# Second block's attention: another order at its entry, joined weight panels, queries and keys finished by VectorE from PSUM

**Trace summary.** The page is one execution under the profiler, slowest core; times in us unless marked ns, Lnnn a source line. Parts: engine busy times, 40 slices in busy tenths (PEclk is TensorE's granted clock), DMA queues, the critical chain, the costliest instruction groups (busy, mean ns, idle before and its releaser), DMA issues.

```text
span 3807.3 us, 42815 instructions
## 1 busy us (share of the span) xinstructions
PE 3660.5 (96%) x16568; PEld 2813.8 (74%) x16568; DVE 1777.2 (47%) x2205; ACT 1082.5 (28%) x1779; POOL 1402.4 (37%) x734
## 2 busy tenths in 40 slices
PE   6999999999999999999999999999899999999999
PEld 5667788887878666788887777877666678766667
DVE  4665123133145665113233145972665579245653
ACT  3334100102212334100101213133465321435542
POOL 2222344432356222344432256433323355233324
PEclk9999999999999999999999999999899999999999
DMA  4000111111134000111111123211101231111122
GB/s 156 28 23 31 53 50 47 44 53 34 36 103 138 28 28 28 47 53 48 47 50 34 39 75 108 101 39 38 34 28 32 81 123 45 33 34 34 33 71 91
DMA packets 74395, 209.25 MB, mean 55 GB/s; under 512 B 8192, under 2 KB 13312, under 8 KB 73728
## 3 DMA queue, kind: packets, MB, share of 16 engines
q1 hardware_dynamic: 53568, 159.08, 13.1%
q10 hardware_dynamic: 20672, 47.95, 3.5%
HBM read 186.02 MB, written 20.97 MB: 54 GB/s over the span
## 4 chain that ended last, share of the span: by engine, by line
PE 89%; DVE 7%; ACT 3%; issue 1%; DMA 0%; POOL 0%; SPq 0%; ACTq 0%; DVEq 0%; POOLq 0%
PE psA L498 45%; PE psT L479 18%; PE psA L479 7%; PE psA L1806 3%; PE psA L719 2%; PE psT L1873 2%; PE psT L1777 1%; PE psT L1782 1%; PE psT L767 1%; PE psT L1850 1%; PE psT L703 1%; PE psT L1847 1%; DVE Hlo L2301 1%; DVE b_negmax L1255 1%; DVE b_wk L2324 1%
## 5 line engine op out<-in xcount | busy, mean ns | idle before, releaser
L445 POOL TENSOR_TENSOR Whi<-stage,credit 128x1024 fp32r<-128x1024 f32 (+2 forms) x364 | 602.4, 1655 | 2357.2 <-PE psA L498 1196.7
L448 POOL TENSOR_TENSOR Wlo<-stage,Whi 128x1024 fp32r<-128x1024 f32 (+2 forms) x364 | 799.7, 2197 | 28.5
L498 PE MATMUL psA<-Hhi,Whi 128*128 128x512 f32 x2240 | 701.0, 394 | 0.4 <-DVE b_ypad L2314 0.4
L498 PE MATMUL psA<-Hlo,Whi 128*128 128x512 f32 x2240 | 690.2, 389 | 0.0
L498 PE MATMUL psA<-Hhi,Wlo 128*128 128x512 f32 x2240 | 689.7, 389 | 0.0
L498 PEld LDWEIGHTS psA<-Hhi,Whi 128*128 128x128 f32 x2240 | 419.2, 188 | 99.6 <-issue 14.6
L498 PEld LDWEIGHTS psA<-Hlo,Whi 128*128 128x128 f32 x2240 | 420.4, 188 | 88.3
L498 PEld LDWEIGHTS psA<-Hhi,Wlo 128*128 128x128 f32 x2240 | 420.4, 188 | 87.9
L479 PE MATMUL psT<-Hhi,Whi 128*128 128x512 f32 x1024 | 426.9, 417 | 41.0 <-DVE b_wk L1278 26.1
L479 PE MATMUL psT<-Hhi,Wlo 128*128 128x512 f32 x1024 | 409.4, 400 | 0.0
L479 PE MATMUL psT<-Hlo,Whi 128*128 128x512 f32 x1024 | 409.4, 400 | 0.0
(11 more groups left out here) (313 smaller groups left out, 4866.7 us busy)
## 6 DMA issues: line engine op xcount, KB each, us to landing
stage<-in_w SPq DMA_DIRECT2D x232, 512.0 KB, 3.3
stage<-in_w SPq DMA_DIRECT2D x68, 256.0 KB, 2.6
xs<-X ACTq DMA_DIRECT2D x8, 2048.0 KB, 8.4
stage<-in_w SPq DMA_DIRECT2D x32, 384.0 KB, 3.1
b_wk<-xs ACTq DMA_DIRECT2D x36, 256.0 KB, 4.9
rope<-in_ropes ACTq DMA_DIRECT2D x4, 1024.0 KB, 4.8
stage<-in_w SPq DMA_DIRECT2D x32, 128.0 KB, 2.1
X<-xs ACTq DMA_DIRECT2D x8, 512.0 KB, 7.3
```

The lines of the kernel that those rows point to most:

```text
L445: pool.tensor_tensor(Whi[:, b, 0:n], stage[:, b, 0:n], credit[:, 0:1].broadcast_to([P, n]), ALU.add).then_inc(s.w_hi, 1)
L448: pool.tensor_tensor(Wlo[:, b, 0:n], stage[:, b, 0:n], Whi[:, b, 0:n].bitcast(F32), ALU.subtract).then_inc(s.w_split, 1)
L498: mm = pe.matmul(dst[h], w[:, cols], r[k][:, h * HALF:(h + 1) * HALF], start=first and k == order[0] and r is rhi and w is whi, stop=last ...
```

**Timings so far.**

| | before |
|---|---|
| time, median of 3 runs | 3807.68 us (3806.63 to 3811.74) |
| profiled execution: its own time, its span | 3809.13 us, 3807.3 us |
| TensorE busy, granted clock | 3660.5 us (96%), 0.988 |
| VectorE, ScalarE, GpSimd busy | 1777.2, 1082.5, 1402.4 us (47%, 28%, 37%) |
| chain that ended last | PE 89%, DVE 7%, ACT 3%, issue 1% |

**Task.**

```python
def _mla_branch(c_q, c_kv, k_rope, q_norm_g, w_uq, kv_norm_g, w_ukv, qk_q_g, qk_k_g, cos, sin):
    q = (_rms_norm(c_q, q_norm_g) @ w_uq).reshape(B, S, 8, 96)             # c_q: 768 wide
    kv = (_rms_norm(c_kv, kv_norm_g) @ w_ukv).reshape(B, S, 8, 64 + 64)    # c_kv: 256 wide
    k_nope, v = kv[..., :64], kv[..., 64:]
    k = jnp.concatenate([k_nope, broadcast(k_rope)], axis=-1)              # 64 + 32
    q, k = _rms_norm(q, qk_q_g), _rms_norm(k, qk_k_g)                      # per head
    q = concat(q[..., :64], _apply_rope(q[..., 64:], cos, sin))
    k = concat(k[..., :64], _apply_rope(k[..., 64:], cos, sin))
    return _causal_attention(q, k, v)                                      # scale 96 ** -0.5

def _layer(x, ...):
    (a, a_glu, z_conv, c_q, c_kv, k_rope, z_mla, u_sg, v_sg, z_sg) = split(_rms_norm(x) @ w_in)
    y_conv = _conv_branch(a, a_glu, ...) * silu(z_conv)
    y_mla = _mla_branch(c_q, c_kv, k_rope, ...) * silu(z_mla)
    y_sg = _sgu_branch(u_sg, v_sg, ...) * silu(z_sg)
    y = concat(_rms_norm(y_conv), _rms_norm(y_mla), _rms_norm(y_sg))
    return x + y @ w_out
```

**Change tried.** Seven things in the second block change together. (1) The scaling of the convolution and gating branches by their norm roots is done in place, ahead of the latent's scaling, where it stood after the latent's last split and wrote to `X`; queries and keys now lie in `X` in turn. (2) The rotary key's halves are exchanged by a shuffle on VectorE, ahead of the scaling of the last two latent tiles; TensorE's product with a swap matrix is gone. (3) The prelude computes the second query piece ahead of the first sums. (4) The `q` and `kv` panels of one head and half, 768 and 256 columns, become one of 1,024. (5) ScalarE copies only the 64 plain rows of a query piece; VectorE gains and rotates the other 64 from PSUM and then releases the bank; the sum of query squares waits for ScalarE alone, and the squares have a buffer for each side. (6) The key root is computed in place in PSUM, where VectorE reads it; the bank is released by VectorE's last key operation, not by ScalarE's logarithm. (7) The query root is finished on ScalarE, with the attention's scale as a bias inside the exponential, in place of two small VectorE operations; the sign goes into the maximum.

```diff
-B2_PRELUDE = [("q", 0, 0, 0), ("kv", 0, 0, 0), ("st", 0, 0, 0), ("ks", 0, 0, 0), ("q", 0, 1, 0), ("vt", 0, 0, 0),
-              ("kv", 0, 1, 0), ("st", 0, 1, 0), ("ks", 0, 1, 0), ("q", 0, 0, 1), ("vt", 0, 1, 0), ("kv", 0, 0, 1),
+B2_PRELUDE = [("q", 0, 0, 0), ("kv", 0, 0, 0), ("q", 0, 1, 0), ("st", 0, 0, 0), ("ks", 0, 0, 0), ("vt", 0, 0, 0),
+              ("kv", 0, 1, 0), ("st", 0, 1, 0), ("q", 0, 0, 1), ("ks", 0, 1, 0), ("vt", 0, 1, 0), ("kv", 0, 0, 1),
               ("st", 0, 0, 1)]
...
-        if kind in ("q", "kv"):
-            out += [((kind, 2 * p + sd, half), Q_LORA_T if kind == "q" else KV_LORA_T, P)]
+        if kind == "q":
+            out += [(("qkv", 2 * p + sd, half), Q_LORA_T + KV_LORA_T, P)]
...
-        Q, PR = [wk[:, 4], wk[:, 5]], [wk[:, 10], wk[:, 11]]
-        K0 = [[wk[:, 6 + sd, r * HALF:(r + 1) * HALF] for sd in (0, 1)] for r in (0, 1)]
+        Q, PR = [X[:, 0], X[:, 1]], [wk[:, 10], wk[:, 11]]
+        K0 = [[X[:, 6 + sd, r * HALF:(r + 1) * HALF] for sd in (0, 1)] for r in (0, 1)]
+        Y_CS = {0: ZC[:, 0], 1: ZC[:, 1], 6: UZ[:, 0], 7: UZ[:, 1]}
...
 # tensor: scores, a piece, ahead of the attention
-                    pe.wait_ge(*q_rot.upto(L, half_at(p, sd, q // 4) + 1))
-                    pe.wait_ge(*k_done.upto(L, half_at(p, sd, q // 4) + 1))
+                    pe.wait_ge(*F.drained(L, ("q", p, sd, q // 4)))
+                    pe.wait_ge(*F.drained(L, ("ks", p, sd, q // 4)))
...
-                    source = ("q" if kind == "st" else "kv", p, sd, half)
-                    if F.buf(source) != F.buf(use):
+                    source = ("kv", p, sd, half)
+                    if kind == "st":
+                        pe.wait_ge(*q_taken.upto(L, half_at(p, sd, half) + 1))
+                    elif F.buf(source) != F.buf(use):
                         pe.wait_ge(*F.drained(L, source))
...
-                pe.wait_ge(*kr_g.upto(L, 1))
-                pe.wait_ge(*T.room(L, "krswap"))
-                full(psT[BOTH, T.buf("krswap")], swapm[QK, :], KR[QK]).then_inc(T.filled_sem, 1)
...
 # scalar: a piece
-                    act.activation(QSQ[QK], psF[QK], ACT.Square)
-                    act.activation(Q[sd][:, c], psF, ACT.Copy, scale=cur[:, C2.qg:C2.qg + 1]).then_inc(F.freed(use), 1)
+                    act.activation(QSQ[sd][QK], psF[QK], ACT.Square)
+                    act.activation(Q[sd][NOPE, c], psF[NOPE], ACT.Copy, scale=cur[NOPE, C2.qg:C2.qg + 1])\
+                        .then_inc(q_taken.sem, 1)
...
-                    act.activation(r, r, ACT.Exp, scale=-0.5).then_inc(q_rs.sem, 1)
+                    act.activation(q_root[:, p % 2, sd, blocks], r, ACT.Exp, bias=lnscale[:, 0:1], scale=-0.5)\
+                        .then_inc(q_rs.sem, 1)
                 elif kind == "ks":
-                    act.activation(RK, psF, ACT.Ln, bias=epsc[:, 0:1], scale=1.0 / M_QK).then_inc(F.freed(use), 1)
-                    act.wait_ge(*F.drained(L, use))
-                    act.activation(RK, RK, ACT.Exp, scale=-0.5).then_inc(k_rs.sem, 1)
+                    root_step.step(act, act.activation(psF, psF, ACT.Ln, bias=epsc[:, 0:1], scale=1.0 / M_QK))
+                    act.activation(psF, psF, ACT.Exp, scale=-0.5).then_inc(k_rs.sem, 1)
...
 # vector: the rotary key, a piece, the maxima, ahead of the attention
-                dve.tensor_tensor(KROT[ROPE], psT[ROPE, T.buf(use)], rope[ROPE, 1], ALU.mult)
-                dve.tensor_tensor(KROT[TURNED], psT[TURNED, T.buf(use)], rope[TURNED, 0], ALU.mult)\
-                    .then_inc(T.freed(use), 1)
+                step(dve.stream_shuffle(KROT[BOTH], KR[BOTH], exchange(16)))
+                dve.tensor_tensor(KROT[ROPE], KROT[ROPE], rope[ROPE, 1], ALU.mult)
+                dve.tensor_tensor(KROT[TURNED], KROT[TURNED], rope[TURNED, 0], ALU.mult)
...
-                    q = Q[sd][BOTH, c]
-                    dve.wait_ge(*F.drained(L, use))
-                    dve.tensor_tensor(q, q, rope[BOTH, 0, c], ALU.mult).then_inc(q_rot.sem, 1)
-                elif kind == "st":
-                    r, blocks = half_root[:, sd, half], slice(half * NT // 2, (half + 1) * NT // 2)
-                    dve.wait_ge(*q_rs.upto(L, u + 1))
-                    dve.tensor_scalar(q_root[:, p % 2, sd, 0, blocks], r, -SCALE, None, ALU.mult)
-                    dve.tensor_scalar(q_root[:, p % 2, sd, 1, blocks], r, SCALE, None, ALU.mult)
+                    dve.wait_ge(*q_taken.upto(L, u + 1))
+                    dve.scalar_tensor_tensor(out=Q[sd][BOTH, c], in0=psF[BOTH], scalar=cur[BOTH, C2.qg:C2.qg + 1],
+                                             in1=rope[BOTH, 0, c], op0=ALU.mult, op1=ALU.mult)\
+                        .then_inc(F.freed(use), 1)
                 elif kind == "ks":
...
-                    dve.tensor_tensor(k[BOTH], KR[BOTH, c], RK[BOTH], ALU.mult)
+                    dve.tensor_tensor(k[BOTH], KR[BOTH, c], psF[BOTH], ALU.mult)
                     dve.scalar_tensor_tensor(out=k[NOPE], in0=RAWKV[NOPE], scalar=cur[NOPE, C2.kg:C2.kg + 1],
-                                             in1=RK[NOPE], op0=ALU.mult, op1=ALU.mult).then_inc(k_done.sem, 1)
+                                             in1=psF[NOPE], op0=ALU.mult, op1=ALU.mult).then_inc(F.freed(use), 1)
...
+                if q in (0, 4):
+                    dve.wait_ge(*q_rs.upto(L, half_at(p, b, q // 4) + 1))
                 dve.wait_ge(*A.filled(L, use))
-                step(dve.reduce_max(rowmax[:, b:b + 1], psA[:, A.buf(use), 0:(q + 1) * P], AX_X))
+                step(dve.reduce_max(rowmax[:, b:b + 1], psA[:, A.buf(use), 0:(q + 1) * P], AX_X, negate=True))
...
+                dve.wait_ge(*roots.upto(L, 3))
+                for m in (0, 1):
+                    scale_by(ZC[:, m], C2.bn + m, ROOT_C).then_inc(c_fin.sem, 1)
                 add_latent(L, 4)
                 add_latent(L, 5)
+                dve.wait_ge(*roots.upto(L, 4))
+                for t in (0, 1):
+                    scale_by(UZ[:, t], C2.bn + 6 + t, ROOT_S).then_inc(s_fin.sem, 1)
...
                 dve.wait_ge(*kr_sq.upto(L, 1))
-                dve.tensor_scalar(KR[BOTH], KR[BOTH], cur[BOTH, C2.kg:C2.kg + 1], None, ALU.mult)\
-                    .then_inc(kr_g.sem, 1)
+                step(dve.tensor_scalar(KR[BOTH], KR[BOTH], cur[BOTH, C2.kg:C2.kg + 1], None, ALU.mult))
+                rotate_key(L)
                 dve.wait_ge(*l_rs.upto(L, 2))
                 for j in range(Q_LORA_T, KT):
                     scale_by(X[:, j], C2.kvn - Q_LORA_T + j, LROOT[1]).then_inc(l_scaled.sem, 1)
-                rotate_key(L)
                 for j in range(KT):
                     dve.wait_ge(*l_hi.upto(L, j + 1))
                     split_low(Hlo[:, j], X[:, j], Hhi[:, j]).then_inc(l_lo.sem, 1)

-                dve.wait_ge(*l_lo.upto(L, KT))
-                dve.wait_ge(*roots.upto(L, 4))
-                dve.wait_ge(*kr_rot.upto(L, 1))
-                for m in (0, 1):
-                    scale_by(X[:, m], C2.bn + m, ROOT_C, src=ZC[:, m]).then_inc(c_fin.sem, 1)
-                for t in (0, 1):
-                    scale_by(X[:, 6 + t], C2.bn + 6 + t, ROOT_S, src=UZ[:, t]).then_inc(s_fin.sem, 1)
                 attention(L)
```

More of the change, by code:

```diff
@@ L11 @@
+import math
 from contextlib import ExitStack
@@ L353 @@
     mask = 256
[L354 to L360, removed]
+    causal = 384
+    dmask = 512
+    xi = 512 + 512
+    zeta = 512 + 768
+    decay = 512 + 1024
+    n = 512 + 1024 + 2
 def build(nc, x, w1, par1, lamv, finalg, w2, par2, pww, sgw, sgb, consts, ropes, ng, out, xs):
@@ L1584, in vector @@
                         else:
-                            dve.wait_ge(env.par2_in, 48)
+                            dve.wait_ge(env.par2_in, 32)
                             step(dve.tensor_tensor(env.gg[:], fing[:], env.norm2, ALU.mult))
@@ L1630, in second_block @@
         half_root = sb("half_root", [P, 2, 2, NT // 2])
-        q_root = sb("q_root", [P, 2, 2, 2, NT])
+        q_root = sb("q_root", [P, 2, 2, NT])
+        lnscale = sb("lnscale", [P, 1])
         cur = sb("cur", [P, C2.n])
         par = sb("par", [P, DEPTH, C2.n])
-        swapm = sb("swapm", [P, 2 * M_ROPE])
+        qsq = sb("qsq", [P, HALF])
         causal = sb("causal", [P, P])
@@ L1728, in half_at, with ks_at @@
             return 4 * p + 2 * half + sd
+        def ks_at(u):
+            return "ks", u // 4, u % 2, u // 2 % 2
         def stash(j, half):
             if j == 5:
-                return K0[0][half]
-            return (X[:, j] if j in O_TILES else wk[:, {2: 9, 3: 12, 4: 13}[j]])[:, half * HALF:(half + 1) * HALF]
+                return RAWKV if half else ypad[:, 0, PAD:PAD + HALF]
+            return (Y_CS[j] if j in O_TILES else wk[:, {2: 9, 3: 12, 4: 13}[j]])[:, half * HALF:(half + 1) * HALF]
         env.norm2 = par[:, 0, C2.norm:C2.norm + KT]
@@ L1818, in piece @@
                 if kind in ("q", "kv", "o"):
-                    w = PAN2[("o", sd) if kind == "o" else (kind, 2 * p + sd, half)]
```

(45 more changed lines are left out.)

21 lines of the change are left out of this document (9 added, 12 removed).

**Effect.** About level: a run takes 0.14% less time than it did.

| | before | after |
|---|---|---|
| time, median of 20 runs each | 3809.31 us (3800.08 to 3812.05) | 3802.86 us (3799.4 to 3808.57) |
| ratio | | 0.9986, 95% interval 0.9979 to 0.9992 |
| profiled execution: its own time, its span | 3809.13 us, 3807.3 us | 3803.74 us, 3801.9 us |

The change made the kernel faster by 0.14%, about 6 us. Forecast were 3783 us and a range of 3771 to 3798: the direction was right, the size was a quarter of what was forecast, and the time lies above the range. A change of less than 0.2% had been given a chance of 0.04.

What follows compares the result with a forecast made beforehand. TensorE sets the end, with slack at the attention entries. Idle time 15 us, clock 7 us and swap product 3.8 us sum to 26 us, less 1 us for held banks: 3807.7 - 25 = 3783 us, range 3771 to 3798.

Steps and rivals of the forecast that it cites:

- What bounds the kernel, and where the slack was: Second block's attention: TensorE nearly full, 166.38 of 170 us busy; slack at layer entries, 10.0 and 10.2 us idle.
- The gain at the entry, 26 us: Entries of both layers' attention: idle time, clock and the dropped swap product together win 26 us.
- 15 us of idle time: Attention entries: about three quarters of TensorE's 20.2 us of idle time should go, 15 us.
- 7 us of clock: Attention entries: about half of the clock's loss fell on work and returns, 7 us.
- 3.8 us for the dropped product with the swap matrix: Attention entries: dropping TensorE's swap product, 1.88 us per layer, gives 3.8 us.
- The forecast's loss by the clock: Attention entries: the clock lost 0.14 of 37 us and 0.22 of 38 us, given as 13.6 us together.
- I expect most of it hidden, and charge 1 us in all: Attention: key pieces' PSUM banks are held longer, but TensorE needs each three uses later; cost 1 us in all.
- ... which run behind the next step's softmax scaling: Attention: VectorE's two key operations, 1.06 and 0.74 us, follow the next step's softmax scaling and hold the key bank.
- the query's shorter copy off the path: Attention's full stretch: shorter query copies on ScalarE lie off the path and count zero.
- Joined panels lie off the path and count zero: Attention's full stretch: joined panels count zero; GpSimd's longer first split should just be ready.
- The new prelude order: Attention entries: second query panel ahead of the first sums gives TensorE 4.36 us more independent work while ScalarE squares.
- The strongest way to a slower kernel: Attention: about 14 later key pieces per layer stall TensorE 1.8 us each, 50 us, about 3832 us; slower given 0.06.

Runs made afterwards that it cites:

- the piece work alone: Against the kernel before: only VectorE's query and key work from PSUM with later bank releases, query root on ScalarE, halves by shuffle; 3815.09 us, ratio 1.0017.

**Why the prediction was wrong.**

**The main cause.** The attention's query and key products and its transposes take turns in three banks of PSUM. The change made VectorE release the banks of queries and keys, where ScalarE released them before, and the later release cost about 22 us, most of what the new entry wins. With the releases given back to ScalarE (which then copies all rows of a query, and puts the key root in SBUF), and all else as changed, the kernel took 3780.9 us where the change as made took 3802.9 us and the kernel before 3809.3 us. Over 40 scores in the middle of an attention the changed kernel needs 174.6 and 172.9 us in its two layers, the kernel with the releases put back 165.4 and 165.5 us, the kernel before 164.7 us. So 9.2 and 7.4 us, about 17 of the 22, are lost there, 7.5 us of each as idle time of TensorE. Some more is lost around it: at the ninth score of the first layer the lead over the kernel before was 11.0 us and not 13.9 us.

**What bounds the kernel, and where the slack was: right.** TensorE sets the end, nearly full inside the attention and idle for 10.0 and 10.2 us at its entries. The forecast took the gain from the entries alone.

**The gain at the entry, 26 us: right in size, by terms that were off both ways.** With the releases put back the lead was 13.9 us at the ninth score of the first layer, and it grew by 13.2 us at the second layer's entry: 27 us, and 28 us in the medians. The forecast added up 15 us of idle time, 7 us of clock and 3.8 us for the dropped product with the swap matrix. Over the same work up to the ninth score, the kernel before first and then the kernel with the releases put back (stretch, its us, busy us and instructions of TensorE, its weight load, VectorE, ScalarE and GpSimd, then TensorE's granted clock, DMA share and GB/s):

```profile
2640.00:2756.00 116.00, 102.22 (x423) 75.92 (x422) 66.47 (x83) 47.65 (x80) 42.32 (x30) 0.91 0.12 37
2640.00:2742.14 102.14, 93.97 (x418) 72.48 (x417) 60.99 (x72) 47.70 (x80) 42.53 (x19) 0.97 0.17 52
```

Idle time fell from 13.8 to 8.2 us, and in the second layer from 13.9 to 8.2 us: 11 us, not 15. The other 16 us came from the clock, 0.91 before and 0.97 and 0.96 after, and from the dropped product, where the forecast had 11 us. That the sum came out is in part luck. (The forecast's loss by the clock is 13.5 us and not 13.6; it changes nothing.)

**"I expect most of it hidden, and charge 1 us in all": this step failed, with 22 us measured for query and key banks together.** The forecast named the mechanism for the keys: a key piece's bank is held until VectorE's two operations. It then priced those operations at 1.8 us and assumed that TensorE would come back to the bank too late to notice. The distance in time wasn't looked up, and could have been. The uses between the steps are a fixed list, and the ring has three banks, so the use that follows in each bank can be written down. A sum of query squares at the last step of a pair lands in the query piece's own bank, with two transposes between. TensorE was back there at 2780.10 us in the first pair, ScalarE's copy ended at 2780.14 us, and VectorE's query operation released the bank at 2781.16 us: TensorE stood idle for 1.21 us. The next pair's first query piece, the transposes of step 7 and the values turned at step 13 land in key banks in the same way, with waits of 0.99, 0.81 and 0.47 us. Between 2,740 and 2,932 us the changed kernel waited 3.6 us on VectorE's query operation and 5.8 us on its last key operation.

**"... which run behind the next step's softmax scaling": this wasn't what held the banks.** Ahead of the key operation before the 0.99 us wait VectorE had been idle for 3.10 us; it waited for ScalarE's exponential. Ahead of the query operation a scaling of 2.23 us did run, but it pushed the operation back by only 0.26 us. In the kernel with the piece work alone and the entry and panels of before, that scaling took 0.76 us, VectorE was idle for 2.44 us before the query operation, and TensorE still waited 0.98 us. What costs is the chain: VectorE's operations can only follow ScalarE's, and the release now follows both.

**The query bank was left out.** The forecast spoke of key banks only and put the query's shorter copy off the path. That change took from ScalarE's copy of the query the release of the bank, and this alone, with the key's release put back, kept the whole loss: 3804.1 us. The key bank held alone left 3799.7 us.

**Why neither release alone wins what both win.** Over the 40 scores, TensorE's idle time fell from 11.9 us in each layer to 8.3 and 8.0 us with the key's release put back, and to 9.3 and 9.2 us with the query's. But the granted clock, 0.99 and 1.00 in the changed kernel, was 0.97 and 0.98 in the first and 0.99 and 0.98 in the second, and where it was lower by 0.02 the stretch got shorter by only 0.2 to 0.5 us. With both put back idle time was 4.4 us and the clock 1.00. The key's release put back alone has a second cost. The key root then lies in SBUF, VectorE's two key operations take up to 1.88 and 2.77 us beside GpSimd's splits where they took 0.69 and 0.74 us reading it from PSUM, the query operation behind them comes later, and transposes waited 2.2 us in the first layer that had not waited before.

**Some waits are followed by a low clock.** The forecast counted the clock at the entry and not here. Behind one of the 1.21 us waits the granted clock of the changed kernel fell to 0.67 over the next 5.2 us, part of it at the low level of 1.2 GHz:

```profile
2781.30:2786.50 5.20, 5.19 (x24) 4.49 (x25) 0.75 (x4) 2.13 (x7) 0.00 (x0) 0.67 0.25 92
```

In the kernel with both releases put back the same work ran at 1.00, but so did the 5.2 us behind the other five waits of this kind in the changed kernel. What decides whether the clock falls isn't shown. The Trainium skill (TensorE: Matmul & The Clock Gate, A second HAM failure mode: psum-queue depth-cycling) tells of a bf16 kernel whose short idles between groups of matmuls, from cycling through PSUM, made the clock swing between its two levels. The traces agree in kind, with one such dip in this stretch of the changed kernel and a clock of 0.97 over 170 us where the query bank alone was held.

**"Joined panels lie off the path and count zero": wrong at the entry.** In the kernel with the releases put back, separate panels cost 13 us (3794.2 against 3780.9 us), so about half of the 28 us gained come from the joined panels. In the full stretch they cost 0.6 and 0.8 us (165.4 and 165.5 us with them, 164.8 and 164.7 us without). At the entry TensorE works through a query and a key-value product in a row; with separate panels it waited 2.7 us for the split of the second query panel, which may begin only when the first key-value product has, and its clock was 0.84 in the 29 us from 2,723 us on, where it was 1.00 with joined panels. How the other half divides among the moved branch scalings, the moved key rotation, the dropped swap product and the query root isn't shown, as none of them was taken out alone.

**The new prelude order: not settled.** It was credited with 4.36 us more of independent work. That row is the product of another query piece; the one that was moved took 5.81 us in the kernel before. Putting the old order back gave 3784.7 us against 3780.9 us with overlapping intervals: behind by 4.1 us in the first layer, and 0.8 us of that won back at the second layer's entry.

**The strongest way to a slower kernel** was priced at 28 waits of 1.8 us, 50 us. It was the right mechanism for the keys, with waits of 0.47 to 0.99 us in place of 1.8 us, three for each of three pairs in a layer. The piece work alone, with the entry of before, made the kernel slower by 8 us (3815.1 against 3807.2 us, ratio 1.0017, interval 1.0007 to 1.0026), since it loses 9.4 us in the full stretch of each attention and wins 4.0 and 5.7 us at the entries. The range was set as if this were nearly excluded; with the bank list in hand it would have reached past 3800 us.

**What to carry to other kernels.**

Where a buffer ring is shared by several kinds of work, an operation moved from one engine to another moves the release too. Before pricing the shorter copy, write down which use takes the same bank next, when TensorE is back at it, and the whole chain that has to end before the new release: here ScalarE's result and then VectorE's operations behind it. TensorE was back at the query's bank just as ScalarE finished, so nearly all that VectorE added was waited for; at a key's bank it was back 1.24 us behind ScalarE's old release, and waited 0.99 us of the 2.1 us that had been added. When parts are taken back one at a time, look at idle time and clock separately, as here in three stretches of four a lower clock went with the shorter idle time and little was won. And try the parts of a change apart: this one held a gain of 28 us and a loss of 22 us.

**What the runs showed of the hardware.**

VectorE's split of a latent tile (two inputs in SBUF) took 1.21 us alone and 2.91 and 3.38 us beside GpSimd's splits; GpSimd's own took 2.74 and 3.22 us where the means for its splits over the whole run are 1.79 and 2.38 us. The timeline of the kernel after, VectorE and GpSimd at the first layer's entry:

```profile
2683.82 2.74 POOL L444 TENSOR_TENSOR Whi<-stage,credit 128x1024 fp32r<-128x1024 f32 x1 [4.64 <-PE psT L478]
2684.73 2.91 DVE L2307 TENSOR_TENSOR Hlo<-X,Hhi 128x1024 fp32r<-128x1024 f32 x1
2686.64 3.22 POOL L447 TENSOR_TENSOR Wlo<-stage,Whi 128x1024 fp32r<-128x1024 f32 x1
2687.56 3.38 DVE L2307 TENSOR_TENSOR Hlo<-X,Hhi 128x1024 fp32r<-128x1024 f32 x1
2690.86 1.21 DVE L2307 TENSOR_TENSOR Hlo<-X,Hhi 128x1024 fp32r<-128x1024 f32 x1
```

This is why the last split lands at 2692.07 us and the first key-value product waits 3.47 us for it, a wait that the profile files under "issue". The Trainium skill (SBUF — State Buffer, SBUF: two separate sides) says that a VectorE operation with two SBUF inputs and a GpSimd operation that reads SBUF share a port pair by an exclusive lock, and that the later one blocks for the whole instruction. The trace agrees in kind: each slowed operation overlaps one of the other engine, and the one behind them runs at 1.21 us. In the kernel with the releases put back and separate panels, where GpSimd's splits at this place are of 768 and 256 columns, VectorE's eight splits took 11.77 us together and not 15.24 us.

The same is seen in the attention. VectorE's two key operations took up to 1.88 and 2.77 us beside GpSimd's splits when they read the key root from SBUF, and 0.69 and 0.74 us when they read it from PSUM. So the new place of the root did make VectorE faster; it was the release of the bank behind it that cost. An operation with one large SBUF input is slowed as well: the softmax scaling of 128x1024 took 0.76 us by itself and 2.06 or 2.23 us beside the splits of joined panels.
